# Two transformer blocks in one kernel: the first loads, the router and the first expert's rows in another order

## The edit

At the start, the rest of the constants and the pooling bands are issued by ScalarE after its casts of the first three weight blocks, and GpSimd waits for those casts before any of its loads. The modulation blocks begin at the second tile of the first feed-forward stage; 10, 11, 11 and 11 are summed in the first four stages and 5 in the fifth.

At the router, the residual is normalized and turned without the modulation, which is applied as a scale and a shift while the turned rows are copied out of PSUM. The logits are formed by expert (8 x 256) and turned. The modulated rows are made beside that. The experts' counts are summed before the ranks of the tokens. The two slot numbers of each token are compared with the numbers 0 to 255, which gives a 0/1 matrix per half of the tokens; products of the modulated rows with it give the first expert's rows, turned, in PSUM. The DRAM rows are still written, for the later experts. The third weight block no longer waits for them, and each expert's number is read as it is needed.

```diff
+ADA_AT = ((0, 10, 1), (10, 11, 0), (21, 11, 0), (32, 11, 0), (43, 5, 0))
...
+def ada_chunk(part):
+    first, n, tile = ADA_AT[part]
+    return lambda i: first + i - tile if tile <= i < tile + n else None
...
+ADA_DONE = [first + n for first, n, _ in ADA_AT]
...
-        AROW, BROW = (T[:, 4 * k:4 * k + 4, :].rearrange("p k t -> p (k t)") for k in range(2))
+        AROW, BROW = XG[:, 0, :], XG[:, 1, :]
+        HOT = SG
...
-            number = [sp.value_load(ORDER[0:1, place:place + 1], min_val=0, max_val=E - 1) for place in range(E)]
+            number = []
...
                 at, n = EXPERT_TILES[i]
+                if i == 0:
+                    number.append(sp.value_load(ORDER[0:1, place:place + 1], min_val=0, max_val=E - 1))
                 for half in range(2):
                     c = gate_up(b0, j, half)
-                    if c == b0 + 2:
-                        sp.wait_ge(xs_written, 16 * 2 * TT)
                     dst = slot(c)[:, 0:8 * n].rearrange("p (k j n) -> p k j n", k=4, j=2)
...
+            pool.wait_ge(hi_ready, RING)
             ada(0)
...
             pool.wait_ge(slots_ready, 1)
-            pool.wait_ge(xr_second, SCALED[N_OFFN] + 1)
+            pool.wait_ge(rows_ready, TT)
             for t in range(TT):
...
             pool.wait_ge(xs_written, 16 * 2 * TT)
-            for place in range(E):
+            for place in range(1, E):
                 n = CHUNKS[place]
-                if place:
-                    pool.wait_ge(v_turned, ROUNDS[place])
+                pool.wait_ge(v_turned, ROUNDS[place])
                 pool.dma_start(XG[:, 0:n, :], XS[SLOT0[place]:SLOT0[place] + n * P, :].rearrange("(t p) n -> p t n", p=P)
...
                 act.dma_start(AR[48 * k:48 * k + 48, :], a[src][0].rearrange("(r n) -> r n", n=P)).then_inc(in_vec, 16)
-            act.dma_start(C[:, FIRST_CONSTS:], a["consts"][:, FIRST_CONSTS:NC]).then_inc(in_const, 16)
-            act.dma_start(BAND_W[:, :], a["window_counts"]).then_inc(in_band, 16)
...
                 prep(c)
+            act.dma_start(C[:, FIRST_CONSTS:], a["consts"][:, FIRST_CONSTS:NC]).then_inc(in_const, 16)
+            act.dma_start(BAND_W[:, :], a["window_counts"]).then_inc(in_band, 16)
             act.wait_ge(in_first, 16)
...
+            square_sum(N_OFFN, 0)
+            square_sum(N_OFFN, 1)
+            second_rows(N_OFFN)
+            for cp in (0, 2):
+                act.wait_ge(x_turned, 4 * TURNED[N_OFFN] + cp + 1)
+                for c in (2 * cp, 2 * cp + 1):
+                    ins = nc.scalar.activation(T[:, c, :], ACC[:, c * S:(c + 1) * S], ACT.Identity,
+                                               bias=MOD[:, 72 + c:73 + c], scale=ADA[:, c:c + 1])
+                ins.then_inc(t_act, 1)
...
-            square_sum(N_OFFN, 0)
-            square_sum(N_OFFN, 1)
...
-            for cp in (0, 2):
-                act.wait_ge(x_turned, 4 * TURNED[N_OFFN] + cp + 1)
-                nc.scalar.copy(T[:, 2 * cp:2 * cp + 2, :], two(ACC[:, 512 * cp:512 * cp + 512])).then_inc(t_act, 1)
...
-            act.wait_ge(rt_vec, 5)
+            act.wait_ge(rt_vec, 6)
             nc.scalar.activation(GATE[:, :, 1:2], GATE[:, :, 0:1], ACT.Exp).then_inc(rt_act, 1)
...
                 nc.scalar.copy(VH[0][:, 2 * cp:2 * cp + 2, :], two(ACC[:, 512 * cp:512 * cp + 512])).then_inc(v_hi, 1)
-            expert_prep(0, 0)
+                if cp == 1:
+                    expert_prep(0, 0)
             expert_prep(0, 1)
...
-            ffn(0, "ffn0", FFN_TILES, N_FFN0, lambda i: i, angles)
+            ffn(0, "ffn0", FFN_TILES, N_FFN0, ada_chunk(0), angles)
...
-            for t in range(TT):
-                inverse(N_OFFN, t)
-                dve.wait_ge(r_done, 2 * N_OFFN + t + 1)
-                if t == 0:
-                    dve.wait_ge(row_done, 5)
-                chain.link(nc.vector.scalar_tensor_tensor(XR[:, t, :], X[:, t, :], RC[:, t:t + 1], AROW, ALU.mult, ALU.mult))
-                nc.vector.tensor_tensor(XR[:, t, :], XR[:, t, :], BROW, ALU.add).then_inc((xr_first, xr_second)[t], 1)
+            inverse(N_OFFN, 0)
+            first_rows(N_OFFN)
+            inverse(N_OFFN, 1)
...
-                nc.vector.tensor_copy(T[:, 2 * cp:2 * cp + 2, :], two(ACC[:, 512 * cp:512 * cp + 512])).then_inc(t_vec, 1)
+                for c in (2 * cp, 2 * cp + 1):
+                    ins = nc.vector.tensor_scalar(T[:, c, :], ACC[:, c * S:(c + 1) * S], ADA[:, c:c + 1],
+                                                  MOD[:, 72 + c:73 + c], ALU.mult, ALU.add)
+                ins.then_inc(t_vec, 1)
...
+            dve.wait_ge(row_done, 5)
+            dve.wait_ge(x_turned, 4 * TURNED[N_OFFN] + 4)
+            for t in range(TT):
+                if t:
+                    dve.wait_ge(xr_second, SCALED[N_OFFN] + 1)
+                chain.link(nc.vector.tensor_tensor(XR[:, t, :], XR[:, t, :], AROW, ALU.mult))
+                nc.vector.tensor_tensor(XR[:, t, :], XR[:, t, :], BROW, ALU.add).then_inc(rows_ready, 1)
...
-            nc.vector.tensor_tensor(LG[:, :, :], MB[:, 0:TT * E].rearrange("p (t e) -> p t e", t=TT),
+            nc.vector.tensor_copy(LT[:, :], ACC[0:E, 0:S]).then_inc(rt_vec, 1)
+            dve.wait_ge(rt_mm, 2)
+            nc.vector.tensor_tensor(LG[:, :, :], ACC[:, 512:512 + TT * E].rearrange("p (t e) -> p t e", t=TT),
...
-            dve.wait_ge(rt_vec, 1)
+            dve.wait_ge(rt_vec, 2)
...
-            dve.wait_ge(rt_vec, 2)
+            dve.wait_ge(rt_vec, 3)
...
-            dve.wait_ge(rt_vec, 3)
+            dve.wait_ge(rt_vec, 4)
...
-            dve.wait_ge(rt_vec, 4)
+            dve.wait_ge(rt_vec, 5)
...
             chain.link(nc.vector.tensor_tensor(PLACE[:, :], PLACE[:, :], RANK[:, :], ALU.add))
-            for t in range(TT):
-                ins = nc.vector.scalar_tensor_tensor(SLOTE[:, t, :], PLACE[:, :], float(P), MB[:, 32 + t * E:32 + (t + 1) * E],
+            dve.wait_ge(rt_mm, 4)
+            for t in range(TT):
+                ins = nc.vector.scalar_tensor_tensor(SLOTE[:, t, :], PLACE[:, :], float(P), ACC[:, 1536 + t * E:1536 + (t + 1) * E],
                                                      ALU.mult, ALU.add)
...
+            at = CONST["window"][0] + P
+            count = C[:, at:at + S]
+            for t in range(TT):
+                chain.link(nc.vector.tensor_scalar(HOT[:, t, :], count, SLOTF[:, t, 0:1], None, ALU.is_equal))
+                nc.vector.scalar_tensor_tensor(HOT[:, t, :], count, SLOTF[:, t, 1:2], HOT[:, t, :],
+                                               ALU.is_equal, ALU.add).then_inc(hot_ready, 1)
             nc.vector.tensor_copy(SLOT[:, :, :], SLOTF[:, :, :]).then_inc(slots_ready, 1)
...
+                if q == 0:
+                    pe.wait_ge(in_const, 16)
                 pe.wait_ge(ada_summed, q + 1)
...
-            pe.wait_ge(in_const, 16)
...
-            ffn(0, "ffn0", FFN_TILES, U_FFN0, lambda i: i)
+            ffn(0, "ffn0", FFN_TILES, U_FFN0, ada_chunk(0))
...
+            turn_rows(N_OFFN)
+            for k in range(DC):
+                if k % 4 == 0:
+                    pe.wait_ge(t_act, k // 4 + 1)
+                elif k % 4 == 2:
+                    pe.wait_ge(t_vec, k // 4 + 1)
+                mm = nc.tensor.matmul(ACC[0:E, 0:S], RW[:, k, :], T[:, k, :], start=(k == 0), stop=(k == DC - 1))
+            mm.then_inc(rt_mm, 1)
+            pe.wait_ge(rt_vec, 1)
+            for t in range(TT):
+                mm = nc.tensor.transpose(ACC[:, 512 + t * E:512 + (t + 1) * E], LT[:, t * P:(t + 1) * P], ident[0:E, 0:E])
+            mm.then_inc(rt_mm, 1)
...
-            turn_rows(N_OFFN)
-            pe.wait_ge(t_act, 2)
-            pe.wait_ge(t_vec, 2)
-            for t in range(TT):
-                for k in range(DC):
-                    mm = nc.tensor.matmul(MB[:, t * E:(t + 1) * E], T[:, k, t * P:(t + 1) * P], RW[:, k, :],
-                                          start=(k == 0), stop=(k == DC - 1))
-            mm.then_inc(rt_mm, 1)
...
-            pe.wait_ge(rt_vec, 6)
+            pe.wait_ge(rt_vec, 7)
...
-            earlier, sums = C[:, at:at + P], C[:, at + P:at + 2 * P]
-            nc.tensor.matmul(MB[:, 32:32 + E], earlier, PICK[:, 0, :], start=True, stop=True)
-            nc.tensor.matmul(MB[:, 32 + E:32 + 2 * E], sums, PICK[:, 0, :], start=True, stop=False)
-            nc.tensor.matmul(MB[:, 32 + E:32 + 2 * E], earlier, PICK[:, 1, :], start=False, stop=True)
-            nc.tensor.matmul(MB[:, 48:48 + E], sums, PICK[:, 0, :], start=True, stop=False)
-            nc.tensor.matmul(MB[:, 48:48 + E], sums, PICK[:, 1, :], start=False, stop=True).then_inc(rt_mm, 1)
+            earlier, sums = C[:, at:at + P], const("ones").broadcast_to([P, P])
+            nc.tensor.matmul(ACC[:, 1024:1024 + E], sums, PICK[:, 0, :], start=True, stop=False)
+            nc.tensor.matmul(ACC[:, 1024:1024 + E], sums, PICK[:, 1, :], start=False, stop=True).then_inc(rt_mm, 1)
```

(60 more changed lines are left out.)

## What the kernel has to compute

```python
def first_block(x, ...):
    cos, sin = rope_tables(S)
    h = x
    k_nope = k_rope = v = None
    for l in range(DEPTH):
        h = h + 0.5 * swiglu(rmsnorm(h, ffn_pre_norm[l]), ffn_pre_wg[l], ffn_pre_wu[l], ffn_pre_wd[l])
        u = rmsnorm(h, mix_norm[l])
        if l < N_A_LAYERS:
            h = h + pool_mixer(u, pool_w[l], pool_scale[l])
        else:
            j = l - N_A_LAYERS
            h = h + mla_attention(u, q_lora_norm[j], w_dq[j], w_uq[j], w_o[j],
                                  k_nope, k_rope, v, cos, sin)
        h = h + 0.5 * swiglu(rmsnorm(h, ffn_post_norm[l]), ffn_post_wg[l], ffn_post_wu[l], ffn_post_wd[l])
        if l == N_A_LAYERS - 1:
            k_nope, k_rope, v = mla_shared_kv(h, kv_in_norm, w_dkv, ckv_norm, w_uk, w_uv, cos, sin)
    return rmsnorm(h, final_norm)

def ada_modulation(c, w, b):
    mod = jax.nn.silu(c) @ w + b
    return jnp.split(mod[:, None, :], 6, axis=-1)

def odd_layer(x, c, cos, sin, ada_w, ada_b, norm_mix, norm_ffn, w_in, w_out,
              router_w, router_b, exp_gate, exp_up, exp_down):
    B, S, _ = x.shape
    sh_m, sc_m, g_m, sh_f, sc_f, g_f = ada_modulation(c, ada_w, ada_b)
    h = rms_norm(x, norm_mix) * (1 + sc_m) + sh_m
    q, k, v, iq, ik, iw = _split(h @ w_in, ODD_SPLITS)
    q = apply_rope_2(q.reshape(B, S, DSA_HEADS, HEAD_DIM), cos, sin)
    k = apply_rope_2(k.reshape(B, S, DSA_KV_HEADS, HEAD_DIM), cos, sin)
    v = v.reshape(B, S, DSA_KV_HEADS, HEAD_DIM)
    iq = apply_rope_2(iq.reshape(B, S, IDX_HEADS, IDX_DIM), cos, sin)
    ik = apply_rope_2(ik.reshape(B, S, 1, IDX_DIM), cos, sin)[:, :, 0]
    iw = iw * (IDX_HEADS ** -0.5 * IDX_DIM ** -0.5)
    o = dsa_attention(q, k, v, iq, ik, iw)
    x = x + g_m * (o.reshape(B, S, -1) @ w_out)
    h = rms_norm(x, norm_ffn) * (1 + sc_f) + sh_f
    return x + g_f * moe_swiglu(h, router_w, router_b, exp_gate, exp_up, exp_down)

def moe_swiglu(h, router_w, router_b, w_gate, w_up, w_down):
    B, S, Dm = h.shape
    t = h.reshape(B * S, Dm)
    logits = (t @ router_w).astype(jnp.float32) + router_b.astype(jnp.float32)
    top_vals, top_idx = lax.top_k(logits, TOP_K)
    gates = jax.nn.softmax(top_vals, axis=-1)
    combine = jnp.sum(jax.nn.one_hot(top_idx, N_EXPERTS, dtype=jnp.float32) * gates[..., None], axis=1)
    combine = combine.astype(h.dtype)
    out = jnp.zeros_like(t)
    for e in range(N_EXPERTS):
        out = out + combine[:, e:e + 1] * swiglu_2(t, w_gate[e], w_up[e], w_down[e])
    return out.reshape(B, S, Dm)
```

## The kernel as it stood

| | before |
|---|---|
| median of three runs | 2281.49 us |
| the profiled execution's own time | 2281.82 us |
| its span | 2280.0 us |
| TensorE matmul busy | 2002.0 us (88%) |
| VectorE busy | 1379.1 us (60%) |
| ScalarE busy | 995.4 us (44%) |
| chain that ended last | PE 72%, issue 10%, DVE 10%, ACT 4%, DMA 3% |

### One profiled run, no edit

One profiled execution on the slowest core, in us unless ns is written; L12 is line 12 of the kernel. 1 busy time (PEld: TensorE's weight loads), 2 busy tenths in 40 slices (PEclk: granted clock), 3 DMA queues, 4 the chain that ended last, 5 costly groups with the idle time before them and its releaser, 6 DMA issues.

```text
span 2280.0 us, 24493 instructions
## 1 busy us (share of the span) xinstructions
PE 2002.0 (88%) x9605; PEld 1651.0 (72%) x9605; DVE 1379.1 (60%) x1870; ACT 995.4 (44%) x1267; POOL 70.7 (3%) x95
## 2 busy tenths in 40 slices
PE   5999799979997789998987899886739999999995
PEld 4787688768876677886766678675637888877774
DVE  5666566656764546776355754557525445478885
ACT  4344434443344434334234433414324444467774
POOL 1000000000000000000000000000010000000000
PEclk9999899989999999998888999888859999999998
DMA  8677377737751246774113485411145656599994
GB/s 290 225 241 239 116 235 240 234 131 239 238 198 32 86 150 207 238 239 143 56 52 120 168 299 185 127 31 60 52 170 197 205 194 230 167 331 364 356 360 165
DMA packets 294058, 433.77 MB, mean 190 GB/s; under 512 B 12180, under 2 KB 244951, under 8 KB 293687
## 3 DMA queue, kind: packets, MB, share of 16 engines
q1 hardware_dynamic: 273696, 356.65, 47.1%
q0 software_dynamic: 18048, 67.97, 8.4%
q10 hardware_dynamic: 2198, 7.58, 0.8%
HBM read 423.25 MB, written 14.68 MB: 192 GB/s over the span
## 4 chain that ended last, share of the span: by engine, by line
PE 72%; issue 10%; DVE 10%; ACT 4%; DMA 3%; POOL 0%; SPq 0%; ACTq 0%; POOLq 0%; DVEq 0%
PE acc L1704 8%; PE acc L1705 8%; PE acc L1706 8%; PE gate_bank L1704 7%; PE gate_bank L1705 7%; PE gate_bank L1706 7%; PE up_bank L1704 6%; PE up_bank L1706 6%; PE up_bank L1705 6%; DVE w_low L1063 3%; PE acc L1840 2%; ACT w_high L648 2%; PE turn_bank L1814 1%; DMA raw<-in_e_ffn_up 1%; DMA raw<-in_ffn_pre_wu 1%
## 5 line engine op out<-in xcount | busy, mean ns | idle before, releaser
L1063 DVE TENSOR_TENSOR w_low<-raw,w_high 128x2048 fp32r<-128x2048 f32 (+5 forms) x388 | 779.7, 2021 | 509.5 <-ACT w_high L648 509.3
L648 ACT CAST w_high<-raw 128x2048 fp32r<-128x2048 f32 (+5 forms) x388 | 651.7, 1691 | 634.3 <-PE acc L1706 305.4
L1704 PE MATMUL acc<-w_high,hidden_high 128*128 128x512 f32 x682 | 275.9, 405 | 16.5 <-DVE hidden_low L1643 9.4
L1705 PE MATMUL acc<-w_low,hidden_high 128*128 128x512 f32 x682 | 269.6, 395 | 0.0
L1706 PE MATMUL acc<-w_high,hidden_low 128*128 128x512 f32 x682 | 268.9, 394 | 0.0
L1704 PE MATMUL gate_bank<-w_high,u_high 128*128 128x512 f32 (+2 forms) x620 | 245.7, 396 | 23.6 <-DVE w_low L1063 16.2
L1705 PE MATMUL gate_bank<-w_low,u_high 128*128 128x512 f32 (+2 forms) x620 | 238.8, 385 | 0.0
L1706 PE MATMUL gate_bank<-w_high,u_low 128*128 128x512 f32 (+2 forms) x620 | 238.7, 385 | 0.0
L1704 PE MATMUL up_bank<-w_high,u_high 128*128 128x512 f32 (+1 forms) x588 | 228.2, 388 | 0.0
L1706 PE MATMUL up_bank<-w_high,u_low 128*128 128x512 f32 (+1 forms) x588 | 227.1, 386 | 0.0
L1705 PE MATMUL up_bank<-w_low,u_high 128*128 128x512 f32 (+1 forms) x588 | 227.0, 386 | 0.0
(11 more groups left out here) (409 smaller groups left out, 2767.4 us busy)
## 6 DMA issues: line engine op xcount, KB each, us to landing
raw<-in_o_exp_gate SPq DMA_DIRECT2D x80, 512.0 KB, 4.8
raw<-in_o_exp_up SPq DMA_DIRECT2D x80, 512.0 KB, 6.3
raw<-in_o_exp_down SPq DMA_DIRECT2D x40, 1024.0 KB, 6.6
raw_ada<-in_e_ada_w POOLq DMA_DIRECT2D x24, 1024.0 KB, 5.5
raw_ada<-in_o_ada_w POOLq DMA_DIRECT2D x24, 1024.0 KB, 5.5
raw<-in_ffn_pre_wg SPq DMA_DIRECT2D x44, 512.0 KB, 5.0
raw<-in_ffn_pre_wu SPq DMA_DIRECT2D x44, 512.0 KB, 6.2
raw<-in_ffn_pre_wd SPq DMA_DIRECT2D x22, 1024.0 KB, 4.9
```

Source lines behind the costliest of these rows:

```text
L648: ins = nc.scalar.copy(dst(WH[c % RING]), src(RAW[RAW_SLOT[c]]))
L1063: ins = nc.vector.tensor_tensor(dst(WL[c % RING]), src(RAW[RAW_SLOT[c]]), dst(WH[c % RING]).bitcast(F32), ALU.subtract)
L1704: nc.tensor.matmul(to, sh, mh, start=first, stop=False, **kw)
L1705: nc.tensor.matmul(to, sh, ml, start=False, stop=False, **kw)
```

## Timing with the edit

New time over old: 0.9893, so faster.

The changed kernel took 2259.02 us (median of four runs, 2254.17 to 2262.61) and the kernel before 2283.3 us on the same chip (2278.62 to 2286.95): a ratio of 0.9893, 95% interval 0.9866 to 0.9921, or 24.3 us less (18 to 31 by the interval).

What follows compares the result with a forecast made beforehand. TensorE's waits at the start and before the experts were taken as the bound, it being busy in most slices elsewhere. Start 4 to 5 us plus router 20 to 21 gave 25: 2281.5 - 25 = 2256.5; predicted 2256 us, between 2247 and 2266.

Steps and rivals of the forecast that it cites:

- The round trip through DRAM leaves the path: Before the experts: the write to the slots and the read back, 8.69 and 6.79 us, leave the path.
- the issuing: Before the experts: some 4 us of issue leave the path with the write and read back.
- The products with the 0/1 matrix: Before the first expert: 16 products of 256 columns, 32 passes at mixed clock, about 9 us, replace the turns.
- the comparisons: Before the first expert: 1 us added; with the products, 6 us more than the turns.
- The logits come sooner: At the router: logits at about 1668 us instead of 1674.4, winning some 6 us.
- VectorE's row products leave the way to the logits: At the router: row products at 1659.33 us leave the logits' path but take VectorE about 5 us beside them.
- The start: Kernel start: holding back other loads brings the first weights and gains earlier, taken as 4 to 5 us.
- the wait for the first weight block: Kernel start: ScalarE's idle 2.75 us until the block landed at 21.01 us goes entirely.
- the earlier gains: Kernel start: the small gain loads share engines with the held-back traffic and should land 2 us earlier.
- the first weight block would land before 18.26: Kernel start: with other queues held back, the block arrives before the casts ahead of it end at 18.26 us.
- The other side: Expert stream: load-bound, so the earlier start returns as waits, and scatter and weights collide; about 2290 us; slower given 0.03.

Runs made afterwards that it cites:

- the start's part alone: The kernel before with only the held-back loads and the modulation blocks from the second tile, router and experts as before: 2278.46 us, ratio 0.9986.
- the router's part alone: The changed kernel with the loads and modulation blocks at the start put back as before: 2258.63 us, ratio 0.9901 of the kernel before.
- the four variants: Kernel before with only the start changed (0.9986); changed kernel with the old start (0.9901), first expert's rows through DRAM (0.9975), or old router front (0.9926).

## Review

### Why the prediction was right

The prediction was 2256 us with a range of 2247 to 2266, 25 us less; 2259.02 was measured, 24.3 us less on the same chip. The main cause is the stretch between the last attention projection and the first expert product: 59.2 us before, 37.4 after, 21.8 us. With this part of the change alone the kernel took 2258.63 us against 2280.9 (ratio 0.9901). That the gain came within 1 us of the forecast is in part luck: the interval of the measured gain is 18 to 31 us, the prediction's own terms for the router (15.5 for write and read, 4 for issue, 6 for the logits, less 6 for the products) add up to 19.5 and not to the 20 to 21 that it took, and the start brought less than it was given.

**The round trip through DRAM leaves the path: right, and the largest part.** From the slot numbers to the first expert product the kernel before took 29.9 us, of which 8.69 were the write of the rows, 6.79 the read back, 4.7 the issuing on GpSimd, 3.69 the turns. The changed kernel takes 15.8: 14.1 us won. With the rows sent through DRAM again and all else of the change kept, the kernel took 2274.09 us, 18.7 us more by the ratios, and this stretch took 33.7 us. That is 3.8 us more than before the change; write and read took 9.36 and 10.13 us, with more weight blocks moving beside them. The products with the 0/1 matrix were put at 9 us at a mixed clock and took 9.84, the comparisons at 1 us and took 1.7. What made up for it is the issuing, which was put at 4 us, and a gain that the prediction left out: ScalarE's cast of the first weight block, on the path for 1.9 us before, now runs beside the products. The trace has both levels of the clock in them: it was 0.50 (1.2 GHz) in the first 4.8 us, after 3.9 us in which TensorE had waited for VectorE's ordering and comparisons, and 0.93 in the rest: 11 of the 32 passes took 4.8 us, the other 21 took 5.1. The Trainium skill, GPSIMD Engine Reference, section "When to use GPSIMD", calls GpSimd the only option for gather and scatter; here the measurement decides otherwise, since a gather of 256 rows of 1024 numbers ran as matrix products in 9.84 us.

**The logits come sooner: right in size, not for the stated reason.** From the last projection product VectorE had the logits after 15.4 us instead of 22.7, 7.3 us against the 6 that were forecast, and the slots after 21.6 instead of 29.3. With the router's front put back alone the slots came after 28.1 us and the kernel took 2263.71 us, 7.5 us more by the ratios, 6.5 in the trace. The prediction had VectorE's row products leave the way to the logits and run about 5 us beside it. That step failed: TensorE's products were done at about 1659.5 us, and VectorE, which works in program order, took the logits at 1663.54 behind the rows, so some 4 us of row work are still on the path. What paid for this stood in no term of the prediction. The squares for the norm are summed ahead of ScalarE's copies of the scale and shift rows (VectorE's first reciprocal root came 2.5 us after the last projection product instead of 7.4), the residual is turned before it is modulated, and the logits' products took 3.6 us instead of 6.98. No run separates these three. TensorE's program has a wait of the same kind: 16 passes that make the gate row stand ahead of the count products, and VectorE stood idle 2.0 us for the counts, against 1.2 us where the logits were formed by token.

**The start: right at the first product, less in the time.** Forecast were 4 to 5 us, of which 2.75 were the wait for the first weight block and 2 the earlier gains. The first product began 4.3 us earlier in the trace (25.49 to 21.20), and the start's part alone took 2278.46 us against 2280.9: 3.2 us by the ratio, 1.1 to 5.5 by its interval. On top of the router's part it is 1.8 us (0.9893 against 0.9901) and not clear of the noise. The step that the first weight block would land before 18.26 us held; the casts began at 16.83 us and waited for no block. The small gains were put 2 us earlier and came 1.3 us earlier (the first turn of them on TensorE began at 12.51 us before and at 11.24 after), and they now set the start. How much of this is left after the first tile varies with the clock: 8 products ran at the lower level (about 0.43 us each instead of 0.23) before it rose in the kernel before, 11 in the changed one, but 6 with the start's part alone and 12 with the router's part alone.

**The other side: the gain given back in the expert stream. It did not happen.** That stream ran at up to 364 GB/s, and an earlier start could have turned into waits for weights. From the first expert product to the end it took 569.1 us before, 570.0 after, and 569.4 to 569.8 in the four variants, one of which changed nothing of the router. At most 1 us was given back. The read back did take longer where more weight blocks moved beside it (10.13 us against 6.79), but with the 0/1 products the first expert no longer waits for it.

### What to carry to other kernels

Where a stage stands still on a write to DRAM and a read back in another order, and the rows are already on chip, a product with a 0/1 matrix can take the gather off the path; price it by its passes at the clock that the wait before it leaves, not at the full one. In a stretch where no engine is full, count what stands ahead in each engine's program as well as what the data need: the logits lay finished for 4 us behind row products that nothing needed yet. At a start, try holding back the loads that the first products don't need (3.2 us here, alone), and then look again at what comes last: here it was thirteen small loads.

### What was not expected of the hardware

The granted clock in the router stretch was 0.57 before and 0.85 after, with nearly the same TensorE work (22.2 and 24.1 us busy). TensorE stood idle 37 us of it before and 13 after; that the clock follows from this is a reading, no run shows it alone. Before, TensorE waited 4.81 us for the rows, and from the logits' products at 1667.4 us to the first expert product the clock was 0.50. After, it was 1.00 in the logits' products, with waits of under 1 us ahead of them. The logits by expert took 3.6 us in 16 passes of 256 columns that began 0.22 us apart, where the logits by token took 6.98 us in 32 passes of 8 columns at 0.50, with the weight loads busy for 6.9 us. How much of the difference is the clock and how much the shape was not tried.

A read of 1 MB back from DRAM took 6.79 us with the weights partly held back and 10.13 us in the kernel that no longer held them. The Trainium skill, SBUF — State Buffer, section "The DMA setup-cost knee", fits a transfer as 2 us and its bytes at 436 GB/s, which makes an estimate of 4.4 us for it; both measurements lie above that, beside other traffic.

The time up to the last projection product varied by more than the start's part is worth: that product ended at 1646.8, 1647.6, 1648.8 and 1653.5 us in four profiled executions whose kernels are the same up to there, so what the start gains is read from the first 40 us and from many runs, not from a single later event.
